# Weighing of the SSD recurrence's inputs from the third pair on: GpSimd to ScalarE (forward) and VectorE (backward)

### What does this kernel compute?

```python
def step(s, inp):                       # qc = C, kc = B, vc = x * dt, ac = log decay of a chunk
    qc, kc, vc, ac = inp
    cum = jnp.cumsum(ac, axis=1)
    cum_t = jnp.moveaxis(cum, 1, -1)
    decay = jnp.exp(jnp.where(lower, cum_t[..., :, None] - cum_t[..., None, :], -jnp.inf))
    scores = jnp.einsum('bigd,bjgd->bgij', qc, kc)
    y = jnp.einsum('bgij,bgrij,bjgrv->bigrv', scores, decay, vc)
    y = y + jnp.einsum('bigd,bgrdv->bigrv', qc, s) * jnp.exp(cum)[..., None]
    last = cum_t[..., -1:]
    w = jnp.exp(last - cum_t)           # the weights of the change, times dt: wdt in the kernel
    s = s * jnp.exp(last)[..., None] + jnp.einsum('bjgd,bjgrv,bgrj->bgrdv', kc, vc, w)
    return s, y
```

### Which lines change?

GpSimd weighs the inputs of the first two pairs alone. From the third pair on the forward direction is written by ScalarE, as eight activations (four chunks, two heads) between `act_decay(p, 3)` and the copy of the pair's output out of PSUM, and the backward direction by VectorE, as one multiplication ahead of the recurrence of the pair before. TensorE waits for two new semaphores in place of the old one.

```diff
+        EARLY_X = 2
 ...
         def pe_states(pe, p):
 
             g = p // 2
-            pe.wait_ge(S("ssd_v"), 2 * p + 2)
+            if p < EARLY_X:
+                pe.wait_ge(S("ssd_v"), 2 * p + 2)
+            else:
+                pe.wait_ge(S("ssd_xf"), p - EARLY_X + 1)
+                pe.wait_ge(S("ssd_xb"), p - EARLY_X + 1)
 ...
+        def act_forward(act, p):
+
+            act.wait_ge(S("ssd_kv"), p - 1)
+            for c in range(NCH - 1):
+                for r in range(2):
+                    cols = slice(64 * r, 64 * r + 64)
+                    ins = act.activation(xw[:, p % 2, 0, c, cols], xs_chunks(p)[:, c, cols], ACT.Copy,
+                                         scale=wdt[:, c, 0, 2 * p + r:2 * p + r + 1])
+            ins.then_inc(S("ssd_xf"), 1)
+
 ...
                     act_skip(act, p)
                     act_decay(act, p, 3)
+                    if EARLY_X <= p + 1 < PAIRS:
+                        act_forward(act, p + 1)
                 if p:
                     tp_full(act, tpf_at(yuse(p - 1)))
 ...
+                if EARLY_X <= p + 1 < PAIRS:
+                    dve.wait_ge(S("ssd_kv"), p)
+                    q = p + 1
+                    dve.tensor_tensor(xw[:, q % 2, 1, :, :].rearrange("p c (h v) -> p c h v", h=2),
+                                      xs_chunks(q).rearrange("p c (h v) -> p c h v", h=2),
+                                      wdt[:, :, 1, 2 * q:2 * q + 2].unsqueeze(3).to_broadcast([128, NCH, 2, 64]), MUL).then_inc(S("ssd_xb"), 1)
                 if p:
                     dve.wait_ge(S("ssd_i"), p)
 ...
-            for p in range(PAIRS):
+            for p in range(EARLY_X):
                 xh = xs_chunks(p).rearrange("p c (h v) -> p c h v", h=2)
 ...
-                if p >= 2:
-                    pool.wait_ge(S("silu"), 16)
-                    pool.wait_ge(S("ssd_kv"), p - 1)
```

### What does the profiler show before the change?

One profiled execution on the slowest core, in us unless ns is written; L12 is line 12 of the kernel. 1 busy time (PEld: TensorE's weight loads), 2 busy tenths in 40 slices (PEclk: granted clock), 3 DMA queues, 4 the chain that ended last, 5 costly groups with the idle time before them and its releaser, 6 DMA issues.

```text
span 1940.2 us, 33176 instructions
## 1 busy us (share of the span) xinstructions
PE 1885.8 (97%) x13269; PEld 1800.1 (93%) x13269; DVE 1311.0 (68%) x2131; ACT 864.2 (45%) x1473; POOL 116.0 (6%) x105
## 2 busy tenths in 40 slices
PE   7999999999998999999999999899999999999999
PEld 4998899999988999999999998866699999999999
DVE  5555956666777688788888877666547863663663
ACT  4645743222535366235335445555535641441551
POOL 0001200000010000000000035411100000000000
PEclk9999999999999999999999999999999999999999
DMA  8221014444322233432443331100013222222222
GB/s 313 87 69 44 18 61 131 137 146 154 97 76 74 79 109 119 141 125 99 145 129 116 101 101 59 46 12 1 1 55 108 84 70 74 76 68 84 73 69 75
DMA packets 57066, 175.96 MB, mean 91 GB/s; under 512 B 7552, under 2 KB 9472, under 8 KB 56832
## 3 DMA queue, kind: packets, MB, share of 16 engines
q1 hardware_dynamic: 55152, 172.17, 27.1%
q10 hardware_dynamic: 1808, 2.36, 0.4%
HBM read 170.05 MB, written 4.46 MB: 90 GB/s over the span
## 4 chain that ended last, share of the span: by engine, by line
PE 87%; DVE 6%; ACT 3%; issue 2%; DMA 1%; SPq 0%; POOL 0%; DVEq 0%; ACTq 0%
PE ps L392 74%; PE ps L2260 2%; PE ps L2245 2%; PE ps L982 1%; PE ps L2209 1%; PE ps L1417 1%; DVE w_lo L378 1%; DVE PT L2378 1%; DVE x L997 1%; PE ps L2208 1%; PE ps L1404 1%; DMA modw<-in_w_modA 1%; ACT yv L1864 1%; ACT w_hi L370 1%; PE ps L1428 1%
## 5 line engine op out<-in xcount | busy, mean ns | idle before, releaser
L370 ACT ACTIVATE w_hi<-raw 128x1024 fp32r<-128x1024 f32 (+1 forms) x221 | 230.4, 1043 | 585.8 <-PE ps L392 585.6
L378 DVE TENSOR_TENSOR w_lo<-raw,w_hi 128x1024 fp32r<-128x1024 f32 (+1 forms) x221 | 270.7, 1225 | 300.7 <-ACT w_hi L370 299.9
L392 PE MATMUL ps<-h_hi,w_hi 128*128 128x320 f32 x1392 | 322.4, 313 | 8.3 <-DVE x L997 3.0
L392 PE MATMUL ps<-h_lo,w_hi 128*128 128x320 f32 x1392 | 318.2, 310 | 2.8 <-DVE h_lo L785 1.6
L392 PE MATMUL ps<-h_hi,w_lo 128*128 128x320 f32 x1392 | 317.8, 310 | 0.0
L392 PEld LDWEIGHTS ps<-h_hi,w_hi 128*128 128x128 f32 x1392 | 231.1, 188 | 14.6 <-issue 4.9
L392 PEld LDWEIGHTS ps<-h_lo,w_hi 128*128 128x128 f32 x1392 | 232.9, 188 | 4.1 <-DVE h_lo L785 2.5
L392 PEld LDWEIGHTS ps<-h_hi,w_lo 128*128 128x128 f32 x1392 | 233.0, 188 | 0.0
L392 PE MATMUL ps<-ya_hi,w_hi 128*128 128x320 f32 (+1 forms) x896 | 207.6, 313 | 0.0
L392 PE MATMUL ps<-ya_hi,w_lo 128*128 128x320 f32 (+1 forms) x896 | 205.0, 310 | 0.0
L392 PE MATMUL ps<-ya_lo,w_hi 128*128 128x320 f32 x896 | 204.0, 309 | 0.0
(11 more groups left out here) (310 smaller groups left out, 3004.5 us busy)
## 6 DMA issues: line engine op xcount, KB each, us to landing
raw<-in_ffn_up SPq DMA_DIRECT2D x88, 512.0 KB, 3.5
raw<-in_hyb_in SPq DMA_DIRECT2D x49, 512.0 KB, 3.9
mrawB<-in_w_modB SPq DMA_DIRECT2D x48, 512.0 KB, 4.4
mrawA<-in_w_modB SPq DMA_DIRECT2D x64, 256.0 KB, 2.7
raw<-in_ffn_down SPq DMA_DIRECT2D x32, 448.0 KB, 3.4
raw<-in_hyb_out SPq DMA_DIRECT2D x16, 512.0 KB, 4.2
raw<-in_ffn_down SPq DMA_DIRECT2D x16, 512.0 KB, 3.6
modw<-in_w_modA SPq DMA_DIRECT2D x12, 512.0 KB, 12.8
```

The lines of the kernel that those rows point to most:

```text
L370: act.activation(w_hi[:, i % 2, 0:n], raw[:, b % RAW, 0:n], ACT.Copy).then_inc(S("w_hi"), 1)
L378: eng.tensor_tensor(w_lo[:, i % 2, 0:n], raw[:, b % RAW, 0:n], w_hi[:, i % 2, 0:n].bitcast(F32), SUB).then_inc(S("w_lo"), 1)
L392: last = pe.matmul(pj(f, c1 - c0)[:, hh, :], w[:, i % 2, k * 128:(k + 1) * 128], v[:, k, c0:c1], start=(k == 0 and n == 0), stop=(k == s.K ...
```

### What were the times without the change?

| | us |
|---|---|
| time, median of 3 runs | 1936.97 (1936.68 to 1938.24) |
| span of the profiled execution | 1940.2 |
| PE busy | 1885.8 (97%) |
| DVE busy | 1311.0 (68%) |
| ACT busy | 864.2 (45%) |
| POOL busy | 116.0 (6%) |

### Faster or slower?

The kernel now needs 0.69% more time.

The changed kernel took 1951.61 us (median of four runs, 1950.61 to 1953.94) beside 1937.2 us before (four runs, 1936.68 to 1938.24): ratio 1.0069, 95% interval 1.0056 to 1.0082, slower by 14.4 us. The profiled execution is the one of 1953.94 us. Later runs put the loss lower; the last experiment gives them.

A forecast was written before the change was run, and what follows sets the result against it. The prediction took ScalarE's stretch of the ring to bound the SSD pairs: 9.48 + 1.7 = 11.2 us each, 67.1 us for pairs two to seven instead of 61.0. With 6.6 us taken as lost, it forecast 1943.6 us, range 1939.8 to 1946.8.

The forecast's parts named there:

- the ring of waits: SSD pairs: VectorE, TensorE and ScalarE wait on each other in turn; without GpSimd, ScalarE's stretch binds, 9.48 us a pair.
- a pair becomes 9.48 + 1.7 = 11.2 us: SSD pairs: eight new ScalarE activations, hidden by nothing, add 1.7 us to the 9.48 us pair without GpSimd.
- the estimated 1.7: ScalarE in a pair: eight half-width activations at 0.21 us each, estimated from 128x128 ones at 0.26 us.
- taking GpSimd away gains about 0.9 us a pair: SSD pairs: 10.39 us beside GpSimd, 9.48 without it; the first recurrence step takes 1.48 us instead of 0.42 beside it.
- VectorE's multiplication falls into idle time: VectorE in a pair: the new multiplication, as large as the 0.82 us one, fits idle time growing to some 2.5 us.
- 6 to 7 us are lost in the pairs, 6.6 taken: Pairs two to seven: 61.0 us become 6 x 11.2 = 67.1, with up to 0.9 more in the second.
- TensorE can't make them up: Around the SSD pairs: TensorE is busy on both sides of the stretch, so the lost 6 to 7 us stay lost.
- The second pair, allowed up to 0.9 us more than the others: Second SSD pair: held by another copy on ScalarE, it may take up to 0.9 us more.
- the kernel therefore takes 1943.6 us: Whole kernel: 1943.6 us, range 1939.8 to 1946.8, with chance 0.81 of being slower by over 0.2%.

The follow-up runs named there:

- the last experiment: Changed kernel, unchanged, run four more times beside seven runs of the kernel before: 1949.9 us beside 1941.57, ratio 1.0044 (1.0027 to 1.0061).

### Why was the prediction right in its mechanism and wrong in its time?

Main cause of the loss: the eight forward activations stand on ScalarE between the fourth load's exponentials and the copy of the pair's output, in the ring of waits that sets a pair's length, and nothing hides them. They cost 1.89 us a pair; pairs two to seven went from 61.0 to 68.4 us. With the same activations behind the fifth load's exponentials a pair took 9.64 us instead of 11.30, and the kernel was as long as before (ratio 1.0005, 0.9996 to 1.0015). Added to the kernel before at the change's place, with no other part of the change, they made it 0.97% slower, and a pair without GpSimd's work beside it took 11.29 us.

The steps of the prediction:

- That a pair becomes 9.48 + 1.7 = 11.2 us. Right; 11.30 was measured. The eight activations took 1.89 us instead of the estimated 1.7, 0.24 each instead of 0.21. The estimate was scaled from activations that read PSUM, and these read SBUF; that this makes the difference is likely, but no run isolates it. The Trainium skill, "VectorE: DVE Perf Modes", section "The TRN2 errata — SBUF-src ops pay a fixed extra latency per instruction", gives ScalarE a larger fixed cost for SBUF than for PSUM sources; an estimate from its figures is 0.24 us for 64 columns, and the trace agrees (1.89 / 8 = 0.236).
- That taking GpSimd away gains about 0.9 us a pair. Right in kind: with the activations out of the ring, pairs fell from 10.39 to 9.64 us. The collisions are gone (the first recurrence step 0.42 us instead of 1.48). With the forward direction left on GpSimd and the backward one alone moved, GpSimd still met the last two additions (2.21 us instead of 1.48), and a pair gained only 0.2 us.
- That VectorE's multiplication falls into idle time. Right: with the backward direction alone moved, a pair without GpSimd's work took 9.47 us with the multiplication in it, and 9.48 before without it.
- That 6 to 7 us are lost in the pairs, 6.6 taken, and TensorE can't make them up. Right in kind, and somewhat small: three profiles of the changed kernel lost 7.4 to 7.9 us there against two of before, and none made them up. The six activation stretches, mis-sized by 0.19 us each, are 1.1 us of it. The second pair, allowed up to 0.9 us more than the others, took 11.87 us, 0.6 more.
- That the kernel therefore takes 1943.6 us, between 1939.8 and 1946.8. This is the step that failed. The sum put everything outside the pairs at nothing, and the range took the spread of three runs, 1.6 us, for that of the kernel. In the first two profiles 4.5 of the 11.9 us between them lay outside the pairs, in stages whose code is the same: 2.7 us at the start and 3.1 in the retention stage, each at a lower granted clock than before, less 1.2 later. Later runs of the kernel before spread over 7 us (1936.8 to 1944.1), the longest at a granted clock of 0.992, the shortest at 0.996 to 0.998. The first comparison put changed runs at 0.991 to 0.994 beside runs of before (1936.7 to 1938.2) as short as later only those at 0.996 to 0.998 were. At equal clock the kernels lay 8.7 us apart where most runs met (7.7 to 10.5 at single clocks), and on a later occasion the ratio was 1.0044 (1.0027 to 1.0061), a loss of 8.3 us. The Trainium skill, "TensorE: Matmul & The Clock Gate", Part 1, calls the clock's rise at a kernel's start run-variable for one kernel; here two profiles of the kernel before were granted 0.93 and 0.90 in their first 50 us.

Of the first 14.4 us, then, 7.4 to 7.9 are the ring's, shown by moving the activations. Most of the rest goes with the granted clock of the executions compared: in the runs of before a thousandth of the clock is worth about 1.1 us (1943.9 us at 0.992, 1937.3 at 0.998), so that a distance of 0.003 to 0.005 would be 3 to 6 us. This is an estimate, since the clocks of the kernel before in the first comparison weren't listed and are argued from their times. In two of three profiles the changed kernel had 0.91 of the clock in the retention stage (the kernel before 0.96 and 1.00 in two), and lost 3 to 6 us there; in the third it had 1.00 and lost nothing. Whether the change makes that likelier stays open. What is left at equal clock (8.7 us apart at 0.994, some 1 us over the pairs') wasn't isolated.

### What carries over to other kernels?

An engine that is idle for half of the time can still stand in the ring that sets a loop's period: look for the operations that the next engine's idle time names as releaser, and put new work behind the last of them. Here a pair was 1.7 us longer with the eight activations ahead of the copy and the exponentials that VectorE waits for than with them behind (11.30 against 9.64 us). A forecast's range must hold the spread of the clock between executions, which a few agreeing runs don't show.

### What did the runs show of the hardware?

- VectorE beside GpSimd: operations with two SBUF inputs were stretched (128x256 from 0.42 to 1.48 us; two of 128x512 from 1.48 to 2.2, and to 3.15 where all of GpSimd's 2.72 us fell on them), the 128x256 additions with one input in PSUM were not (0.42 us beside GpSimd and without it). The Trainium skill, "GPSIMD Engine Reference", section "Specifications", says that GpSimd shares its SBUF interfaces with VectorE and contends with VectorE instructions of two SBUF inputs; the trace agrees (1.48 us instead of 0.42).
- TensorE's clock fed a delay back. With the activations added to the kernel before, 2.9 us of idle TensorE stood at the start of three pairs in turn; the 4.5 us from just before the end of the first such stretch were granted 0.63 in the mean, partly the 1.2 GHz level. Pairs with a stretch at the lower level took 14.3 and 14.5 us beside GpSimd's work where one at the full clock took 12.97, and 13.07 without that work where one at the full clock took 11.29. In the changed kernel, with idle stretches of 1.2 and 0.8 us a pair, the clock stayed at 1.00 from the second pair to the last.
